# Streaming encoder step: one old-state load fewer, three small jobs reordered, and the last normalisation and store regrouped

**Trace summary.** One profiled execution on the slowest core, in us unless ns is written; L12 is line 12 of the kernel. 1 busy time (PEld: TensorE's weight loads), 2 busy tenths in 40 slices (PEclk: granted clock), 3 DMA queues, 4 the chain that ended last, 5 costly groups with the idle time before them and its releaser, 6 DMA issues.

```text
span 911.0 us, 12598 instructions; the slowest of 8 cores (898.8 to 911.0 us)
## 1 busy us (share of the span) xinstructions
PE 865.4 (95%) x5048; PEld 625.8 (69%) x5048; DVE 607.9 (67%) x705; ACT 541.6 (59%) x716; POOL 246.9 (27%) x339
## 2 busy tenths in 40 slices
PE   3999999999999989898999999999999999999995
PEld 3999989877777757666546866666666666655553
DVE  2643323443255496573887697999899989988775
ACT  3642422543454352337768578878887778866674
POOL 0003922593479799991010000000000000000001
PEclk9999989999999999998999999999999999999998
DMA  8754442343542488888999999999999999999992
GB/s 239 130 96 61 55 54 56 71 109 75 100 95 63 76 156 137 181 193 261 296 280 338 324 310 342 341 344 328 341 334 346 337 333 338 331 340 333 340 330 92
DMA packets 62717, 202.93 MB, mean 223 GB/s; under 512 B 17149, under 2 KB 19457, under 8 KB 48738
## 3 DMA queue, kind: packets, MB, share of 16 engines
q1 hardware_dynamic: 59782, 199.20, 76.1%
q0 software_dynamic: 608, 1.78, 0.6%
q10 hardware_dynamic: 2268, 1.14, 0.5%
HBM read 200.27 MB, written 1.83 MB: 222 GB/s over the span
## 4 chain that ended last, share of the span: by engine, by line
PE 80%; DMA 10%; DVE 7%; ACT 2%; issue 1%; POOL 0%; SPq 0%; POOLq 0%; ACTq 0%; DVEq 0%
PE psum L1271 32%; PE psum L754 23%; DMA raw<-in_w_down 7%; PE psum L726 4%; PE psum L765 4%; PE psum L778 2%; DVE lo L1767 2%; DMA raw<-in_w_in 2%; DVE lo L1786 2%; PE psum L1285 1%; PE psum L848 1%; PE psum L837 1%; DMA g_rows<-in_g_post_ffn 1%; PE psum L860 1%; PE psum L906 1%
## 5 line engine op out<-in xcount | busy, mean ns | idle before, releaser
L1782 DVE SCALAR_TENSOR_TENSOR lo<-raw,g_col,hi 128x1024 fp32r<-128x1024 f32 x192 | 219.2, 1191 | 23.4 <-ACT hi L1331 20.6
L1331 ACT ACTIVATE hi<-raw,g_col 128x1024 fp32r<-128x1024 f32 x192 | 196.9, 1076 | 41.4 <-PE psum L1271 38.5
L1767 DVE SCALAR_TENSOR_TENSOR lo<-raw,g_col,hi 128x512 fp32r<-128x512 f32 (+1 forms) x96 | 111.9, 1206 | 113.4 <-ACT hi L1313 59.4
L1786 DVE TENSOR_TENSOR lo<-raw,hi 128x1024 fp32r<-128x1024 f32 x128 | 150.4, 1219 | 31.4 <-ACT hi L1334 31.2
L1334 ACT ACTIVATE hi<-raw 128x1024 fp32r<-128x1024 f32 x128 | 128.3, 1053 | 53.1 <-PE psum L1271 33.9
L754 PE MATMUL psum<-hi,xt_hi 128*128 128x512 f32 x320 | 133.6, 418 | 7.6 <-DVE lo L1767 7.6
L1271 PE MATMUL psum<-hi,ht_hi 128*80 128x512 f32 x352 | 138.4, 393 | 1.6 <-ACT sg L1721 1.6
L1271 PE MATMUL psum<-lo,ht_hi 128*80 128x512 f32 x352 | 138.1, 392 | 0.0
L1271 PE MATMUL psum<-hi,ht_lo 128*80 128x512 f32 x352 | 138.1, 392 | 0.0
L754 PE MATMUL psum<-hi,xt_lo 128*128 128x512 f32 x320 | 128.3, 401 | 0.0
L754 PE MATMUL psum<-lo,xt_hi 128*128 128x512 f32 x320 | 128.2, 401 | 0.0
(11 more groups left out here) (423 smaller groups left out, 1255.3 us busy)
## 6 DMA issues: line engine op xcount, KB each, us to landing
raw<-in_w_down SPq DMA_DIRECT2D x44, 1024.0 KB, 29.8
raw<-in_w_in SPq DMA_DIRECT2D x64, 512.0 KB, 7.0
raw<-in_w_gate SPq DMA_DIRECT2D x32, 1024.0 KB, 13.9
raw<-in_w_up SPq DMA_DIRECT2D x32, 1024.0 KB, 17.4
raw<-in_w_out SPq DMA_DIRECT2D x16, 1024.0 KB, 10.3
raw<-in_w_gate SPq DMA_DIRECT2D x16, 768.0 KB, 24.6
raw<-in_w_up SPq DMA_DIRECT2D x16, 768.0 KB, 24.8
xrow<-in_x_rows SPq DMA_DIRECT2D x4, 1024.0 KB, 12.2
```

The source lines that it names most:

```text
L1331: act.activation(hi_of(n)[:, half], raw_of(n)[:, half], ACT.Copy, scale=g_col[:, k:k + 1]).then_inc(hi_ready, 1)
L1767: m = dve.scalar_tensor_tensor(out=lo_of(n)[:, cols], in0=raw_of(n)[:, cols], scalar=g_col[:, k:k + 1], in1=hi_of(n)[:, cols].bitcast(F32) ...
L1782: dve.scalar_tensor_tensor(out=lo_of(n)[:, half], in0=raw_of(n)[:, half], scalar=g_col[:, k:k + 1], in1=hi_of(n)[:, half].bitcast(F32), op ...
L1786: dve.tensor_tensor(lo_of(n)[:, half], raw_of(n)[:, half], hi_of(n)[:, half].bitcast(F32), ALU.subtract).then_inc(lo_ready, 1)
```

**Timings so far.**

| | us |
|---|---|
| median of 3 runs | 908.8 (908.57 to 909.79) |
| the profiled execution's own time | 912.81 |
| its span, slowest core (7) | 911.0 |
| spans of the eight cores | 898.8 to 911.0 |
| PE busy | 865.4 (95%) |
| DVE / ACT / POOL busy | 607.9 / 541.6 / 246.9 |

**Computes.**

```python
# mLSTM: new state from the old one (q, k, v from the input projection)
c_new = decay[..., None, None] * c0 + jnp.einsum('bhs,bshv,bshd->bhvd', ws, v, k)
z = jax.nn.gelu(ys)
gate = jax.nn.sigmoid(z @ p['w_glu'] + p['b_glu'])
mix = jnp.concatenate([out_a, z * gate], axis=-1) @ p['w_out']      # 2048 x 2048
x = x + rmsnorm(mix, p['g_post_mix'])
hf = rmsnorm(x, p['g_pre_ffn'])
ff = (jax.nn.silu(hf @ p['w_gate']) * (hf @ p['w_up'])) @ p['w_down']  # d_ff = 5632
x = x + rmsnorm(ff, p['g_post_ffn'])      # rmsnorm(y, g) = y / sqrt(mean(y*y) + eps) * g
```

**Patch.**

- The old mLSTM state was loaded twice, once for the queries and once for the update. Now GpSimd copies the first load (512 KB) into the second buffer, and VectorE's third weighting of keys waits for that copy.
- One ring slot joins at unit 49 where it joined at unit 48. Unit 48 takes an ordinary slot of the ring, which is free when unit 36 is done.
- Around the opening of `w_out`, TensorE turns the heads before keys 2 and 3, and VectorE weights keys 2 and 3 after the `lo` of unit 38 where it did so before it.
- The spreading of the last norm's weight moves from before the last 4 units to before the last 12, and its copies out of PSUM with it.
- The last unit comes in two transfers of 512 KB.
- At the end, columns 0 to 1535 are multiplied by the norm's weight as soon as their sums of squares are taken; the factor of the rows and the residual add then follow in one instruction each on VectorE. GpSimd adds only the last 512 columns, and the stores go out in the order 0, 1, 3, 2.

```diff
--- before.py
+++ after.py
@@ -86,7 +86,7 @@
 DEAD_X = {26: U_GLU, 28: U_GLU + 1, 31: U_GLU + 2}
 
 
-RAW3_JOIN = {U_GLU + RAW3 + 1: RAW3 - 3, U_FFN + RAW3 - 2: RAW3 - 2, U_FFN + RAW3 - 1: RAW3 - 1}
+RAW3_JOIN = {U_GLU + RAW3 + 2: RAW3 - 3, U_FFN + RAW3 - 2: RAW3 - 2, U_FFN + RAW3 - 1: RAW3 - 1}
 
 
 A_PAIRS = 26
@@ -624,6 +624,11 @@
                     sp.wait_ge(cs_done, 1)
                 elif n >= U_GLU:
                     sp.wait_ge(unit_done, RAW3_BEFORE[n] + 1)
+                if n == N_UNITS - 1:
+
+                    sp.dma_start(as_unit(raw_of(n), k)[:, 0:2, :], src[:, 0:2, :]).then_inc(raw_loaded(n), 16)
+                    sp.dma_start(as_unit(raw_of(n), k)[:, 2:4, :], src[:, 2:4, :]).then_inc(g_loaded, 16)
+                    return
                 sp.dma_start(raw_of(n)[:, 0:halves(n)[1].stop].rearrange("p (k n) -> p k n", k=k), src
                              ).then_inc(raw_loaded(n), 16)
 
@@ -670,7 +675,7 @@
                     load(DEAD_X[n])
             for n in range(U_GLU + 3, N_UNITS):
                 load(n)
-            for c in range(4):
+            for c in (0, 1, 3, 2):
                 if c < 3:
                     sp.wait_ge(y_ready, c + 1)
                 else:
@@ -1146,15 +1151,15 @@
                 row_unit(n, psum[0:TO, c, :], (z_hi, z_lo), slice(0, TO), 4 * j, j == 0, j == 1
                          ).then_inc(unit_done, 1)
 
-            turn_keys(2)
-            turn_keys(3)
-
             pe.wait_ge(oa_ready, 1)
             for k in range(8):
                 m = pe.transpose(psum[:, 2 + k // 4, TO * (k % 4):TO * (k % 4 + 1)],
                                  oa[:].rearrange("p h v -> p (h v)")[:, P * k:P * (k + 1)], ident[0:TO, 0:TO])
                 if k % 4 == 3:
                     m.then_inc(oat_done, 1)
+            turn_keys(2)
+            turn_keys(3)
+
             def turn_gate(c):
                 pe.wait_ge(glu_evac, c + 1)
                 for k in range(4):
@@ -1253,6 +1258,10 @@
             for n in range(U_FFN, FFN_LAST):
                 stage, b, k = FFN_UNITS[n - U_FFN]
                 w = parts_of(n)
+                if n == FFN_FIRST["down", 2]:
+
+                    pe.wait_ge(h_lo_ready, HGROUPS)
+                    turn_g(3 * KT)
                 if stage == "down":
                     pe.wait_ge(h_lo_ready, 4 * b + k // 4 + 1)
                     bank, width = 0, D
@@ -1274,8 +1283,6 @@
                 m.then_inc(unit_done, 1)
                 if n in TURN_AFTER:
                     turn_hidden(TURN_AFTER[n])
-            pe.wait_ge(h_lo_ready, HGROUPS)
-            turn_g(3 * KT)
             for n in range(FFN_LAST, N_UNITS):
                 w = parts_of(n)
                 for k in range(4):
@@ -1325,7 +1332,9 @@
                     act.wait_ge(y_done, BLOCKS)
                 elif n >= U_GLU + HI3:
                     act.wait_ge(unit_done, n - HI3 + 1)
-                for half in halves(n):
+                for i, half in enumerate(halves(n)):
+                    if n == N_UNITS - 1 and i:
+                        act.wait_ge(g_loaded, 16 * 5)
                     if n >= U_FFN and FFN_UNITS[n - U_FFN][0] != "down":
                         k = 2 * KT + FFN_UNITS[n - U_FFN][2]
                         act.activation(hi_of(n)[:, half], raw_of(n)[:, half], ACT.Copy,
@@ -1626,8 +1635,6 @@
             for b in range(2):
                 act.activation(cts[:, 2 * b:2 * b + 2, 0:DV], psum[:, 6 + b, :].rearrange("p (h v) -> p h v", h=2),
                                ACT.Copy).then_inc(cts_ready, 1)
-            act.dma_start(c0n[:], a["state_mlstm_c"][0, 0].rearrange("h (v p) d -> p (h v) d", v=2)
-                          ).then_inc(c0_loaded, 16)
             hi(U_GLU + 1)
             hi(U_GLU + 2)
             act.wait_ge(den_read, 1)
@@ -1732,10 +1739,12 @@
                         act.wait_ge(unit_done, down_end(g - HBUFS))
                     act.activation(h_hi[g % HBUFS][:].rearrange("p k n -> p (k n)"),
                                    psum[:, turn_bank(g), 0:4 * TO], ACT.Copy).then_inc(h_hi_ready, 1)
-                if n in (FFN_LAST, FFN_LAST + 1):
-                    for q in range(2 * (n - FFN_LAST), 2 * (n - FFN_LAST) + 2):
+                g_first = FFN_FIRST["down", 2] + 1
+                if n in (g_first, g_first + 1):
+                    for q in range(2 * (n - g_first), 2 * (n - g_first) + 2):
                         act.wait_ge(g_turned, 4 + q + 1)
-                        act.activation(mix[:, 512 * q:512 * (q + 1)], psum[0:TO, 4 + q, :], ACT.Copy)
+                        act.activation(mix[:, 512 * q:512 * (q + 1)], psum[0:TO, 4 + q, :], ACT.Copy
+                                       ).then_inc(g_kept, 1)
                 if (stage, b, k) == ("down", NFB - 1, 0):
 
                     act.activation(stat[0:TO, 0, 4:5], ones[0:TO, :], ACT.Sqrt)
@@ -2068,6 +2077,9 @@
 
             def weigh_keys(t):
                 dve.wait_ge(kt_done, t + 1)
+                if t == 2:
+
+                    dve.wait_ge(c0_loaded, 32)
                 dve.tensor_tensor(kw[:, t, :, :], psum[:, 6 + t % 2, :].rearrange("p (h d) -> p h d", h=H),
                                   dt_last[:, t, :, :].to_broadcast([P, H, P]), ALU.mult).then_inc(kw_ready, 1)
 
@@ -2116,12 +2128,12 @@
                 dve.wait_ge(gate_ready, 4 * q + 4)
                 half = slice(4 * q, 4 * q + 4)
                 dve.tensor_tensor(ob[:, half, :], z[:, half, :], gates[:, half, :], ALU.mult).then_inc(ob_ready, 1)
-            weigh_keys(2)
-            weigh_keys(3)
             dve.wait_ge(ob_ready, 2)
             dve.wait_ge(ob_hi, 2)
             dve.tensor_tensor(ot_lo[:, 8:, :], ob[:], ot_hi[:, 8:, :].bitcast(F32), ALU.subtract).then_inc(ob_lo, 1)
             lo(U_OUT + 2)
+            weigh_keys(2)
+            weigh_keys(3)
             lo(U_OUT + 3)
             dve.wait_ge(kt_done, TT)
             dve.tensor_tensor(kw_s[:], psum[0:DSEQ, 6, :].rearrange("p (h d) -> p h d", h=H),
@@ -2207,18 +2219,24 @@
                                       ALU.subtract).then_inc(h_lo_ready, 1)
 
 
+            dve.wait_ge(g_kept, 8)
+            for c in range(3):
+                dve.wait_ge(ff_sums, c + 1)
+                cols = slice(512 * c, 512 * (c + 1))
+                dve.tensor_tensor(mix[:, cols], psum[0:TO, c, :], mix[:, cols], ALU.mult).then_inc(ff_normed, 1)
             dve.wait_ge(ff_sums, 4)
             after(dve.tensor_reduce(stat[0:TO, 0, 7:8], stat[0:TO, 3, 4:8], AX.X, ALU.add))
             mean_of(stat[0:TO, 1, 7:8], stat[0:TO, 0, 7:8], D).then_inc(norm_mean, 1)
             dve.wait_ge(norm_root, 3)
             after(dve.reciprocal(stat[0:TO, 3, 7:8], stat[0:TO, 2, 7:8]))
-            for c in range(4):
+            cols = slice(512 * 3, 512 * 4)
+            dve.scalar_tensor_tensor(out=mix[:, cols], in0=psum[0:TO, 3, :], scalar=stat[0:TO, 3, 7:8],
+                                     in1=mix[:, cols], op0=ALU.mult, op1=ALU.mult).then_inc(ff_normed, 1)
+            dve.wait_ge(ff_normed, 3)
+            for c in range(3):
                 cols = slice(512 * c, 512 * (c + 1))
-                dve.scalar_tensor_tensor(out=mix[:, cols], in0=psum[0:TO, c, :], scalar=stat[0:TO, 3, 7:8],
-                                         in1=mix[:, cols], op0=ALU.mult, op1=ALU.mult).then_inc(ff_normed, 1)
-            dve.wait_ge(ff_normed, 4)
-            cols = slice(512 * 3, 512 * 4)
-            dve.tensor_tensor(xres[:, cols], xres[:, cols], mix[:, cols], ALU.add).then_inc(y_last_ready, 1)
+                dve.scalar_tensor_tensor(out=xres[:, cols], in0=mix[:, cols], scalar=stat[0:TO, 3, 7:8],
+                                         in1=xres[:, cols], op0=ALU.mult, op1=ALU.add).then_inc(y_ready, 1)
 
 
         @block.gpsimd
@@ -2379,6 +2397,11 @@
             pool.dma_start(n_old[:], a["state_mlstm_n"][0]).then_inc(n_loaded, 16)
 
 
+            pool.wait_ge(c0_loaded, 16)
+            pool.wait_ge(y_done, BLOCKS)
+            pool.tensor_copy(c0n[:], c0_old[:]).then_inc(c0_loaded, 16)
+
+
             pool.wait_ge(kw_ready, TT)
             pool.wait_ge(oa_ready, 1)
             pool.wait_ge(m_stored, 32)
@@ -2399,10 +2422,8 @@
             pool.dma_start(o["c_s"].rearrange("h (v p) d -> p (h v) d", v=2), c0n[:]).then_inc(out_stored, 16)
 
 
-            for c in range(3):
-                pool.wait_ge(ff_normed, c + 1)
-                pool.tensor_tensor(xres[:, 512 * c:512 * (c + 1)], xres[:, 512 * c:512 * (c + 1)],
-                                   mix[:, 512 * c:512 * (c + 1)], ALU.add).then_inc(y_ready, 1)
+            pool.wait_ge(ff_normed, 4)
+            pool.tensor_tensor(xres[:, 512 * 3:], xres[:, 512 * 3:], mix[:, 512 * 3:], ALU.add).then_inc(y_last_ready, 1)
 
 
 # ---- launch: the cores' rows, states and padding; every core has all weights ----
```

**Effect.** The kernel needs nearly the same time, 0.4% less.

| | before | changed |
|---|---|---|
| median of six executions, us | 909.25 | 906.26 |
| ratio to before | | 0.996 (0.9945 to 0.9975) |
| the profiled execution's own time, us | 912.81 | 904.82 |
| its span, slowest core, us | 911.0 (core 7) | 903.0 (core 0) |

The ratio says 3.6 us less, with an interval of 2.3 to 5.0 us; 4.8 us had been forecast. Two of the six executions of the changed kernel had a lower granted clock on one die; the ratio leaves them out, the median of six does not.

What follows compares the result with a forecast made beforehand. From about 460 to 890 us the weight stream was taken as the bound (DMA share 1.00, 338 GB/s). 1.0 + 1.7 + 2.1 = 4.8 us off 908.8 gave 904.0, stated as 904.2 us, range 902.4 to 906.8.

Steps and rivals of the forecast that it cites:

- the stream: Opening of w_out: unit 48 goes out 1.2 us sooner in an ordinary slot, of which 1 us was expected.
- the transposes: Before TensorE's last four units: 16 transposes, 1.91 us of its path, move to where it is starved; 1.7 us counted.
- the tail: After the root: one multiplication and three fused ones remain, last store near 906.4 instead of 908.6; 2.1 us counted.
- The state not loaded: Opening of w_out: 512 KB less to load, 1.5 us at 338 GB/s, mostly lengthens the same hole; counted as nothing.
- The rival named in the forecast: Last units bound by landing, ScalarE and VectorE; tail saving lost: 908.5 to 909.5 us; within 0.2% 0.08, slower 0.02.
- Some slowing: In the tail: the remaining VectorE instructions slow somewhat beside GpSimd, last store still near 906.4; no separate size.

**Why the prediction was right on the direction and too high on the size.**

The forecast was 904.2 us (a sum of 4.8 us off 908.8, in the range 902.4 to 906.8). The first comparison gave the ratio 0.996 (0.9945 to 0.9975), 3.6 us less, and the second, on another occasion, 0.9975 (0.9959 to 0.9991), 2.3 us less. Each of the three terms of the sum was too high, the stream and the transposes by most of their size. The traces account for about 2 us, 1.4 of the tail and up to some 0.6 at the last units; the first comparison's other 1.6 us has no cause in them. So it is in part luck that the first figure came so near to the forecast: 2.3 us off 908.8 is 906.5 us, just inside the range.

**The main cause is the tail.** From TensorE's last matmul to the program's end it takes 9.7 us in both profiled executions of before and in the changed kernel with the old tail (9.71, 9.70 and 9.68 us, means of eight cores), and 8.3 to 8.4 us in all five with the new tail. That is 1.4 us, seen on each core, and it is the only saving that stands out from one execution's difference to the next. With the tail alone the kernel took 0.9979 (0.9962 to 0.9995) of before's time, as much as all of the change in the second comparison, within the intervals. With everything but the tail it took 0.9982 (0.9967 to 0.9998), so by the slowest core the rest of the change is worth 1.6 us (0.2 to 3.0); by the mean of the eight cores' spans it is 0.6 us, within 0.8, where the tail alone gives 1.7 and the whole change 1.8. So the size of the rest isn't settled. What the traces allow for it is some 0.6 us at the last units (below). The new opening brings TensorE from `w_glu` to the FFN 0.3 to 0.5 us sooner (82.2 to 82.4 against 82.7 us), but between executions with streams of the same rate the last weights land no sooner for it.

**The stream was to give 1 us through an earlier transfer of unit 48 (1 MB of weights); nothing of it is shown to arrive.** The mechanism was right as far as it went: unit 48 was issued 1.1 us sooner, the queue's wait for the gated z fell from 6.8 to 0.4 us, and 30 us behind the start of `w_glu` the weights were 0.17 MB ahead, 0.5 us. The failed step was to carry that advance to the end. From 68 to 77 us after the start of `w_glu` the queue waits 8.8 us in one piece for the matmuls of the new state, whose buffers become two more slots, and goes dry again (share 0.65 on the mean of the cores, from 75 to 80 us after `w_glu`, in both kernels). That wait's end is set by TensorE, which was only 0.3 us earlier, and at 80 us the weights stood where they stood before. At equal rates the last weights land 454.6 and 455.1 us after the start of `w_glu` with the new opening and 454.4 us without it. The 8.8 us wait stood in the same view as the one that was counted; a dry stretch passes an advance on only if the queue doesn't run dry again.

**The state not loaded was counted as nothing, and nothing of it is seen in the time.** The share of the transfers in the first 5 us of `w_glu` fell from 0.77 to 0.39 on the mean of the cores: the time of the 512 KB became idle. No run leaves out this load alone.

**The 16 transposes moved off the last units were to give 1.7 us; at most some tenths of it arrive.** The failed step was to count all of their time as time of TensorE's path to the end. Each unit goes from its landing through ScalarE's rounding (`hi`) and VectorE's rest (`lo`) to TensorE, and with the transposes in their old place the last four units' operands lay ready for TensorE by a small margin only: the least margin was 0.4 and 0.5 us on the mean of the cores in the two executions of before and 0.7 us with the tail alone, and no work taken off TensorE ahead of them can save more than that. With the transposes moved it is 0.05 to 0.06 us on every core: TensorE now waits for `lo`. On the slowest core of a changed kernel and of before, profiled beside each other, it stood 2.0 us in its last four units, in two waits, against nothing before; on the mean these units take 12.5 to 12.7 us in the changed kernel where they had taken 11.3 to 11.5, and with the transposes alone put back 11.3 us on every core. The inputs came no sooner because the transfers set their time: in every profiled execution `hi` of the fifth to third unit from the end begins 0.07 us after its landing. From the last landing to TensorE's end it takes 6.0 us without the moved transposes and the last unit's two transfers and 5.4 us with both, on the mean over the executions. How these 0.6 us divide between the two is open, and they are no more than one execution differs from the next. The rival named in the forecast, that the last units are bound by their landing and by ScalarE and VectorE, is what happened to this term.

**The tail was to give 2.1 us and gave 1.4.** The step that failed is the size of the three fused instructions that multiply by the rows' factor and add the residual. Their own line, core 0 of the changed kernel, with min, median and max in ns, beside GpSimd's add:

```profile
L2238 DVE SCALAR_TENSOR_TENSOR xres<-mix,stat,xres x3: 737/741/1749, 896.9 to 899.2; 80x512 f32<-80x512 f32 x3
L2426 POOL TENSOR_TENSOR xres<-xres,mix x1: 1692/1692/1692, 897.0 to 897.0; 80x512 f32<-80x512 f32 x1
```

Two of the three took 0.74 us. The one that began while GpSimd was adding took 1.75 us, and ended 0.55 us after GpSimd did; this is so on all 40 cores of the five executions with the new tail. That one microsecond is more than the 0.7 us that were missing. The Trainium skill, SBUF — State Buffer, section "Who interferes with whom", says that a VectorE instruction with two inputs in SBUF contends for a shared port with a GpSimd instruction that reads SBUF, and that the port pair is locked, not shared out. The trace agrees: 1.75 against 0.74 us on VectorE, and 1.69 us for GpSimd's add. No run has the fused instructions without GpSimd's add beside them. "Some slowing" had been allowed for, without a number; the old tail had some, before, core 7 and core 1:

```profile
905.54 1.11 DVE L2221 TENSOR_TENSOR xres<-xres,mix 80x512 f32<-80x512 f32 x1
L2404 POOL TENSOR_TENSOR xres<-xres,mix x3: 1253/1257/1703, 891.4 to 893.9; 80x512 f32<-80x512 f32 x3
```

The GpSimd add that took 1.70 us is the third, beside VectorE's add.

**The first pair of traces misleads.** It shows TensorE's end 4.5 us sooner after `w_glu`'s start, which looks as if stream and spreading had paid fully. But all eight cores moved 68.2 MB in 200 us there, against 67.4 MB; profiled beside each other, the changed kernel and before moved 67.7 MB both, and TensorE's ends were 460.9 and 460.4 us. What was different in the first pair was the rate of the stream, 1.1%. Over the 375 us from 80 us behind the start of `w_glu` to the last landing that is 4 us, and the last landings are 4.0 us apart.

**What to carry to other kernels.**

An advance of a transfer stream is worth only what is left of it behind the next place where the stream runs dry for another reason: list all long waits of the queue in order, and credit the gain only behind the last. Where TensorE runs without a gap behind a piece of side work, look at when each of its inputs was ready before crediting the removal of that work: the least margin behind it is all that can be saved, and the rest turns into a wait. In a short tail, give VectorE's two-input instructions and GpSimd's adds separate times, and when a gain is near 1% compare mid-stream rates before subtracting two traces. Take both traces on one chip.

**What was not expected of the hardware.**

The rate of the saturated stream differed between occasions by more than the change was worth: 67.2, 67.4, 67.7 and 68.2 MB per 200 us and core, 336 to 341 GB/s. It was alike on all eight cores of an execution (within 0.4 MB) and on all executions profiled in one batch: 67.2 MB in the three kernels profiled on one chip, 67.7 MB in the three profiled on another. Before's median was 915.95 us on the first of these chips and 913.35 us on the second. Whether the chip sets the rate or the occasion is open, as each of the two was used once. And GpSimd's add of 80 x 512 floats took 1.25 us beside VectorE instructions that read PSUM, but 1.69 us beside those that read both inputs from SBUF.
